# Level scores of two token tiles in one matrix product, odd tiles with their keys in reversed order

### Which function is being tuned?

```python
u = rmsnorm(h, g_mix); z = u @ w_in                 # 2048 x 7184
# 8 HGRN2 heads (dk = dv = 128) and 4 GLA heads (dk 128, dv 256), each:
#   S_t = diag(a_t) S_(t-1) + k_t v_t^T ;  o_t = S_t^T q_t
b = jnp.cumsum(log_a)                               # within a chunk
decay = jnp.exp(jnp.where(causal, b[t] - b[s], -jnp.inf))
scores = jnp.einsum('bhtc,bhsc,bhtsc->bhts', q, k, decay)
o = jnp.einsum('bhts,bhsv->bhtv', scores, v) + (q * exp(b)) @ state
# per-head rmsnorm, * silu(gate); then h += y @ w_out, the MLP, the gate, the final rmsnorm
```

### What does the change do?

The queries of two neighbouring tiles (even and odd) now meet one set of 128 stationary keys: the even tile's keys stand at their places in a block's left half, the odd tile's keys in reversed order, which puts them into the places that the even tile leaves free. So kl holds 256 columns instead of 512 and needs no zeros; a level is two products of 128 columns instead of four of 64. All that has keys of odd tiles on the partitions is reversed too: kk for the diagonal (`kk_back`), the cross product's keys (`kd_back`), the values ahead of their transposes (`zv_back`), and the masks, which GpSimd makes at the start. The write of kl becomes two instructions of 128 columns for each level. Level 2 leaves `early_scores` and is made at step 3 of the next unit's product (in the first head nine steps in: step 6 + 3).

```diff
@@ -59,6 +59,7 @@
 PART_AT = {1: (0, 0), 3: (0, 1), 5: (0, 2), 7: (0, 3), 8: (1, 0), 10: (1, 1), 12: (1, 2), 14: (1, 3)}
 BEHIND = 5
 FIRST_BANK = 6
+AFTER = 3
 
...
@@ -225,7 +226,10 @@
         kk = mx("kk", [P, S])
         b = mx("b", [P, S])
         tmp = mx("tmp", [P, 3, S])
-        kl = mx("kl", [P, 4, S])
+        kl = mx("kl", [P, 4, 256])
+        kk_back = mx("kk_back", [P, NT // 2, P])
+        kd_back = mx("kd_back", [P, P])
+        zv_back = mx("zv_back", [P, 2, NT // 2, P])
         ql = mx("ql", [P, 4, 256])
         conv_in = mx("conv_in", [P, CONV - 1 + S])
 
...
+        def tiles_of(t, odd):
+
+            return t.rearrange("q (a b c) -> q b a c", b=2, c=P)[:, odd, :, :]
+
+        def back(t):
+
+            return t[:, :, ::-1]
+
+        def left_of_tiles(t, lv, odd):
+
+            v = t.rearrange("q (a b n c) -> q b a n c", b=2, n=P // (2 << lv), c=2 << lv)[:, odd, :, :, 0:1 << lv]
+            return v[:, :, ::-1, ::-1] if odd else v
+
+        def packed(t, lv, odd):
+
+            v = t.rearrange("q (a n c) -> q a n c", n=P // (2 << lv), c=2 << lv)
+            return v[:, :, :, 1 << lv:2 << lv] if odd else v[:, :, :, 0:1 << lv]
...
@@ -1501,11 +1533,32 @@
                 v.wait_ge(sig_step, SIG_V * n)
                 v.tensor_scalar(ez[:], z, -EXP_MAX, None, ALU.max).then_inc(sig_step, 1)
 
-            def apply_silu(hd, what, j, z, scale=1.0):
+            def apply_silu(hd, what, j, z, scale=1.0, also=None):
 
                 refine_inverse(hd.sigmoid(what, j))
+                if also is not None:
+                    v.scalar_tensor_tensor(out=back(also), in0=tiles_of(z, 1), scalar=-scale, in1=tiles_of(inverse, 1),
+                                           op0=ALU.mult, op1=ALU.mult).then_inc(kk_turned, 1)
+                    v.wait_ge(kk_turned, hd.h + 1)
                 v.scalar_tensor_tensor(out=z, in0=z, scalar=-scale, in1=inverse, op0=ALU.mult, op1=ALU.mult)\
                     .then_inc(sig_step, 1)
+
+            def apply_values(hd, j):
+
+                refine_inverse(hd.sigmoid("conv", 2 + j))
+                z = zv[:, j, :]
+                v.scalar_tensor_tensor(out=back(zv_back[:, j, :, :]), in0=tiles_of(z, 1), scalar=-1.0,
+                                       in1=tiles_of(inverse, 1), op0=ALU.mult, op1=ALU.mult)
+                v.scalar_tensor_tensor(out=tiles_of(z, 0), in0=tiles_of(z, 0), scalar=-1.0, in1=tiles_of(inverse, 0),
+                                       op0=ALU.mult, op1=ALU.mult).then_inc(sig_step, 1)
+
+            def evacuate_values(unit, bk):
+
+                v.wait_ge(z_done, unit.u + 1)
+                ps = bank[unit.slot if bk is None else bk][:, :]
+                v.tensor_tensor(back(zv_back[:, 0, :, :]), tiles_of(ps, 1), tiles_of(rs_u[:, :], 1), ALU.mult)
+                v.tensor_tensor(tiles_of(zv[:, 0, :], 0), tiles_of(ps, 0), tiles_of(rs_u[:, :], 0), ALU.mult)\
+                    .then_inc(z_evac, 1)
 
             def forget_gate(hd, between=None):
 
@@ -1518,6 +1571,7 @@
                     between()
                 n = hd.sigmoid("key")
                 refine_inverse(n)
+                v.tensor_scalar(back(kk_back[:, :, :]), tiles_of(inverse, 1), minus_one_plus_lb[:, ds(hd.h, 1)], None, ALU.mult)
                 v.tensor_scalar(kk[:], inverse, minus_one_plus_lb[:, ds(hd.h, 1)], None, ALU.mult)\
                     .then_inc(sig_step, 1)
                 v.wait_ge(decay_act, hd.before(5, 3) + 5)
@@ -1565,7 +1619,9 @@
                     v.wait_ge(exp_ready, L + 1)
                     if lv >= 4:
                         v.wait_ge(scores_done, L - 3)
-                    v.tensor_tensor(left(kl[:, lv % 4, :], lv), left(kk[:, :], lv), left(d, lv), ALU.mult)
+                    for odd in range(2):
+                        v.tensor_tensor(packed(kl[:, lv % 4, :], lv, odd), left_of_tiles(kk[:, :], lv, odd),
+                                        left_of_tiles(d, lv, odd), ALU.mult)
                     v.tensor_tensor(halves(ql[:, lv % 4, :], lv), right(zq[:, :], lv), right(d, lv), ALU.mult)\
                         .then_inc(level_ready, 1)
@@ -1578,7 +1634,9 @@
             def cross_products(hd):
                 v.wait_ge(cross_exp, hd.H + 1)
                 kd, qd = tmp[:, 2, :], tmp[:, 0, :]
-                v.tensor_tensor(kd[:, 0:3 * P], kd[:, 0:3 * P], kk[:, 0:3 * P], ALU.mult)
+                v.tensor_tensor(tiles_of(kd, 0)[:, 0:2, :], tiles_of(kd, 0)[:, 0:2, :], tiles_of(kk[:, :], 0)[:, 0:2, :],
+                                ALU.mult)
+                v.tensor_tensor(kd_back[:, ::-1], row(kd, 1), row(kk, 1), ALU.mult)
                 v.tensor_tensor(row(kd, 3), row(kd, 3), row(kk, 0), ALU.mult)
                 v.tensor_tensor(qd[:, 0:2 * P], qd[:, 0:2 * P], zq[:, P:3 * P], ALU.mult)
@@ -1670,7 +1728,7 @@
                     alpha_in(hd)
                     conv(hd, 0, kk[:], hd.h + 4)
                     alpha_out(hd)
-                    apply_silu(hd, "conv", 0, kk[:])
+                    apply_silu(hd, "conv", 0, kk[:], also=kk_back[:, :, :])
                     evacuate(hd.unit(1), conv_in[:, CONV - 1:])
                 elif prev:
                     forget_gate(hd)
@@ -1701,10 +1759,10 @@
                 if hd.gla:
                     conv(hd, 2, zv[:, 0, :], hd.h * 2 + 8)
                     slot(4)
-                    apply_silu(hd, "conv", 2, zv[:, 0, :])
+                    apply_values(hd, 0)
                     evacuate(hd.unit(3), conv_in[:, CONV - 1:])
                 else:
-                    evacuate(hd.unit(2), zv[:, 0, :], None if prev else FIRST_BANK)
+                    evacuate_values(hd.unit(2), None if prev else FIRST_BANK)
                 if hd.gla:
                     conv(hd, 3, zv[:, 1, :], hd.h * 2 + 9)
                 else:
@@ -1713,7 +1771,7 @@
                     early_y()
                 place_early(hd)
                 if hd.gla:
-                    apply_silu(hd, "conv", 3, zv[:, 1, :])
+                    apply_values(hd, 1)
                 level_products(hd, range(EARLY + 1, LEVELS - 1))
                 if hd.gla:
                     evacuate(hd.unit(4), zg[:, 0, :])
@@ -2289,17 +2347,17 @@
                     pe.wait_ge(z_evac, hd.unit(1).u + 1)
                 pe.wait_ge(y_ready, hd.H)
                 for t in range(NT):
-                    last = pe.matmul(bank[2][:, t * P:(t + 1) * P], row(kk, t), row(zq, t), start=True, stop=True)
+                    last = pe.matmul(bank[2][:, t * P:(t + 1) * P], kk_back[:, t // 2, :] if t % 2 else row(kk, t), row(zq, t), start=True, stop=True)
                 last.then_inc(diag_done, 1)
-                for lv in range(EARLY):
+                for lv in range(EARLY - 1):
                     level_scores(hd, lv)
 
             def level_scores(hd, lv):
                 pe.wait_ge(level_ready, LEVELS * hd.H + lv + 1)
                 bk, at = LEVEL_AT[lv]
-                for t in range(NT):
-                    last = pe.matmul(bank[bk][:, at + t * 64:at + (t + 1) * 64], kl[:, lv % 4, t * P:(t + 1) * P],
-                                     ql[:, lv % 4, t * 64:(t + 1) * 64], start=True, stop=True)
+                for t in range(NT // 2):
+                    last = pe.matmul(bank[bk][:, at + t * P:at + (t + 1) * P], row(kl[:, lv % 4, :], t),
+                                     row(ql[:, lv % 4, :], t), start=True, stop=True)
                 last.then_inc(scores_done, 1)
 
             def late_scores(hd):
@@ -2314,7 +2372,7 @@
                 pe.matmul(bank[6][:, 2 * P:3 * P], row(kd, 0), row(qd, 0), start=True, stop=True)
                 pe.matmul(bank[6][:, 3 * P:4 * P], row(kd, 2), row(qd, 3), start=True, stop=True)
                 pe.matmul(bank[7][:, 0:2 * P], row(kd, 3), qd[:, P:3 * P], start=True, stop=True)
-                pe.matmul(bank[7][:, 2 * P:4 * P], row(kd, 1), qd[:, P:3 * P], start=True, stop=True)\
+                pe.matmul(bank[7][:, 2 * P:4 * P], kd_back[:, :], qd[:, P:3 * P], start=True, stop=True)\
                     .then_inc(cross_done, 1)
 
             def values(hd):
@@ -2325,7 +2383,8 @@
                     pe.wait_ge(z_evac, hd.unit(2).u + 1)
                 for v in range(hd.vt):
                     for t in range(NT):
-                        last = pe.transpose(bank[2 + v][:, t * P:(t + 1) * P], zv[:, v, t * P:(t + 1) * P], ident[:, :])
+                        last = pe.transpose(bank[2 + v][:, t * P:(t + 1) * P], zv_back[:, v, t // 2, :] if t % 2 else row(zv[:, v, :], t),
+                                            ident[:, :])
                 last.then_inc(vT_done, 1)
 
@@ -2393,7 +2452,8 @@
                 product(hd.unit(2), 0, FIRST_BANK)
                 product(hd.unit(3), hd.unit(3).u, hd.unit(3).slot, rows=range(SPLIT))
                 early_scores(hd)
-                product(hd.unit(3), hd.unit(3).u, hd.unit(3).slot, rows=range(SPLIT, KT))
```

(42 more changed lines are left out.)

### What does the profiler show before the change?

How to read it: one execution, slowest core, us unless ns; L and a number is a source line. 1 busy time by engine, 2 the same in 40 slices (tenths; PEclk the granted TensorE clock), 3 DMA queues, 4 the chain that set the end, 5 groups by cost and what they waited for, 6 DMA issues and landing times.

```text
span 2466.4 us, 35396 instructions
## 1 busy us (share of the span) xinstructions
PE 2434.6 (99%) x13711; PEld 2123.0 (86%) x13711; DVE 1925.5 (78%) x2378; ACT 1205.2 (49%) x1787; POOL 152.4 (6%) x152
## 2 busy tenths in 40 slices
PE   8999999999999999999999999999999999999997
PEld 7888888888888788999999999998888888888885
DVE  6766666688888535888888888899999999996456
ACT  6444444344544434566666666653333433345445
POOL 5111111111111000000000000000000000000111
PEclk9999999999999999999999999999999999999999
DMA  5323223332232533566666666696654665543322
GB/s 173 86 68 85 68 68 85 86 85 70 68 85 68 156 134 117 147 204 203 202 195 193 193 193 193 199 370 242 229 184 166 239 223 221 199 143 112 113 94 101
DMA packets 381406, 373.72 MB, mean 152 GB/s; under 512 B 5532, under 2 KB 311352, under 8 KB 379224
## 3 DMA queue, kind: packets, MB, share of 16 engines
q1 hardware_dynamic: 381008, 371.81, 47.3%
q10 hardware_dynamic: 264, 0.08, 0.0%
HBM read 304.76 MB, written 67.11 MB: 151 GB/s over the span
## 4 chain that ended last, share of the span: by engine, by line
PE 62%; DVE 3%; ACT 1%; issue 1%; DMA 0%; DVEq 0%; ACTq 0%
PE bank L2261 20%; PE bank L2262 20%; PE bank L2263 20%; DVE w_lo L2002 1%; DVE h L2048 0%; DVE w_lo L2139 0%; PE bank L2636 0%; DMA ring<-in_w_down 0%; PE bank L2534 0%; DVE gate_e L2165 0%; DVE h L2168 0%; PE bank L2338 0%; ACT gate_inv L1355 0%; ACT w_hi L1339 0%; DVE gate_e L2161 0%
## 5 line engine op out<-in xcount | busy, mean ns | idle before, releaser
L2261 PE MATMUL bank<-u_hi,w_hi 128*128 128x512 f32 x896 | 363.7, 406 | 0.0
L2263 PE MATMUL bank<-u_hi,w_lo 128*128 128x512 f32 x896 | 350.4, 391 | 0.0
L2261 PE MATMUL bank<-w_hi,forms 128*128 128x512 f32 x896 | 349.5, 390 | 0.7 <-DVE h L2048 0.7
L2262 PE MATMUL bank<-u_lo,w_hi 128*128 128x512 f32 x896 | 349.5, 390 | 0.0
L2263 PE MATMUL bank<-w_hi,forms 128*128 128x512 f32 x896 | 348.6, 389 | 0.0
L2262 PE MATMUL bank<-w_lo,forms 128*128 128x512 f32 x896 | 348.6, 389 | 0.0
L2261 PE MATMUL bank<-xs,w_hi 128*128 128x256 f32 x1024 | 290.5, 284 | 4.1 <-issue 4.1
L2262 PE MATMUL bank<-xs,w_hi 128*128 128x256 f32 x1024 | 290.3, 283 | 0.0
L2263 PE MATMUL bank<-xs,w_lo 128*128 128x256 f32 x1024 | 290.2, 283 | 0.0
L1275 ACT ACTIVATE w_hi<-ring 128x1024 fp32r<-128x1024 f32 x124 | 132.1, 1066 | 214.9 <-PE bank L2263 135.8
L1466 DVE TENSOR_TENSOR w_lo<-w_raw,w_hi 128x2048 fp32r<-128x2048 f32 x70 | 163.7, 2339 | 73.4 <-ACT w_hi L883 73.4
(11 more groups left out here) (304 smaller groups left out, 5370.5 us busy)
## 6 DMA issues: line engine op xcount, KB each, us to landing
w_raw<-in_w_in SPq DMA_DIRECT2D x56, 1024.0 KB, 5.6
forms_scratch<-stage SPq DMA_DIRECT2D x32, 1792.0 KB, 11.7
forms<-forms_scratch SPq DMA_DIRECT2D x56, 1024.0 KB, 8.1
ring<-in_w_down SPq DMA_DIRECT2D x39, 1024.0 KB, 5.1
w_raw<-in_w_up SPq DMA_DIRECT2D x32, 1024.0 KB, 7.9
raw<-in_w_up SPq DMA_DIRECT2D x32, 1024.0 KB, 7.5
w_raw<-in_w_down SPq DMA_DIRECT2D x25, 1024.0 KB, 5.2
ring<-in_w_pg SPq DMA_DIRECT2D x18, 1024.0 KB, 5.0
```

Source lines behind the costliest of these rows:

```text
L2261: pe.matmul(ps, whi, xhi, start=start, stop=False, skip_group_check=shared)
L2262: pe.matmul(ps, whi, xlo, start=False, stop=False, skip_group_check=shared)
L2263: return pe.matmul(ps, wlo, xhi, start=False, stop=stop, skip_group_check=shared)
```

### How fast was the old version?

| | |
|---|---|
| time, median of 3 | 2468.24 us |
| time of the profiled execution | 2468.48 us |
| span of that execution | 2466.4 us |
| PE busy | 2434.6 us (99%) |
| PEld (weight load) busy | 2123.0 us (86%) |
| DVE (VectorE) busy | 1925.5 us (78%) |
| ACT (ScalarE) busy | 1205.2 us (49%) |
| PE in the chain that ended last | 62% of the span |
| granted TensorE clock, mean | 0.996 of full speed |

### What was expected?

TensorE was taken to set the time, if VectorE keeps up: 23 us from HGRN2 heads plus 6 us from GLA heads make 29 us, with a few 0.28 us waits some 31 us: 2437 us, 8 in 10 between 2429 and 2444.

### What happened to the run time?

Change in run time: -1.2%.

The changed kernel takes 2438.18 us, the median of four runs (2437.05 to 2438.51), against 2468.49 us for the kernel before, the median of four. The ratio is 0.9876, 95% interval 0.9859 to 0.9893: 30 us faster. The profiled execution took 2438.51 us.

What follows compares the result with a forecast made beforehand.

Steps and rivals of the forecast that it cites:

- The main cause: Score products of the heads: halved records at about 0.11 us each remove 2.9 us a head, 35 us in all.
- the move of level 2: Level 2 in the next unit removes a 0.28 us wait in some heads; one more switch gives about that back.
- the HGRN2 heads: In eight HGRN2 heads VectorE's added work fits into its idle time, so 8 x 2.9 = 23 us stay.
- the GLA term: Four GLA heads: TensorE waits about 1.5 us for next first weights; each head keeps 1.4 us, together 6 us.
- VectorE's added work: Second instruction for each kl, reversed key copies and split value writes give VectorE 1.1 to 1.9 us more a head.
- The way to the other side: Reversed VectorE accesses several times slower than 0.28 us; every head's products wait, time rises to about 2480 us; slower: chance 0.02.

### Why was the prediction right, and where it wasn't?

The forecast was 2437 us (2429 to 2444) and the kernel takes 2438.18 us, against 2468.49 us before. The main cause was right. That the total came so near is in part luck: the move of level 2 gave more than forecast and the first head less than nothing, so that the HGRN2 heads came to 24.0 us against 23, and the GLA term came out right by another mechanism than the one forecast.

**The cause of the gain: 336 of 672 score matmuls less, at an unchanged pace.** The prediction took the pace from the timeline, 0.108 us for a record with 64 columns and 0.111 us with 128, and got 2.9 us a head, 35 us in all. This held. With the wide products split again into narrow ones, and all else of the change left in, the kernel took 2464.97 us, 26.8 us more, and an HGRN2 head 55.73 us instead of 52.73: 3.0 us for 28 records, and 3.2 us in the first GLA head (80.94 us against 77.74). TensorE's busy time fell by 35.6 us, the span by 29.6 us: the last two GLA heads could hardly shorten.

**The move of level 2: mis-sized.** The prediction said that it removes a wait of 0.28 us in some heads and that a further switch from unit to scores gives as much back, so nothing was left. The HGRN2 heads got 3.47 us shorter, not 2.9. Going from before to the split products, which have the move but not the halving, an HGRN2 head fell from 56.20 to 55.73 us, so the move is worth 0.47 us with the old number of products. Both parts of the term were off. The profile counts the 0.28 us from the end of the record before; counted from start to start, that record began at about 279.55 us (277.93 + 15 x 0.108) and level 2 at 280.10, 0.44 us later than the pace of 0.11 us. And the switch costs next to nothing: in the GLA heads, which had no such wait, the heads with the move and with split products take 80.94 us against 80.91 before.

With the halved products and level 2 put back, the kernel took 2446.47 us and an HGRN2 head 54.12 us, so there the move is worth 1.39 us: TensorE is through levels 0 and 1 sooner, VectorE has level 2 no earlier, and TensorE stood 1.14 us in each head. What the prediction missed is that a faster consumer turns a small wait into a large one; the halving alone, in the old place, gives 56.20 - 54.12 = 2.1 us a head, and the two parts together 3.47 us. The HGRN2 intervals from the second head to the first GLA head gave 24.6 us where 23 us were forecast for all eight.

**VectorE's added work: mis-sized.** It was put at 1.1 to 1.9 us a head. VectorE's busy time grew by 1.5 us in the whole kernel, 0.1 us a head: the writes of kl are busy for 12.0 us more (52.9 to 64.9 us), but the writes of ql behind them for 14.5 us less (54.5 to 40.0 us). VectorE's round of a GLA head, which includes its waits for ScalarE, is 80.65 us with the additions and 80.19 us with all of them left out, 0.46 us a head. That the additions fit into the idle time of the HGRN2 heads held: from the second head to shortly before the end of the second GLA head (75 to 598 us) the view of waits lists none of TensorE.

**The GLA heads: right in sum by luck, wrong in mechanism.** The prediction read that VectorE works there without a pause, with 2.3 us of slack before the next head's first weights, and let each of four heads lose 1.5 us of 2.9, because TensorE comes earlier and VectorE's added work makes it later: 6 us stay. The four intervals gave 3.17, 2.58, 0.25 and 0.17 us, 6.2 us together. The loss is not the same in each head but grows, as a lag does: VectorE's round is 80.65 us, TensorE alone needs 77.74. VectorE is still 3.1 us ahead at the end of the first GLA head (5.7 us before the change), TensorE waits 0.33 us at the end of the second, and from then on VectorE's round sets the time. VectorE does pause, for ScalarE: 9.5 us in a round.

Nor is it the added work that does this: with all of VectorE's added instructions left out the last two GLA intervals still took 80.18 and 80.26 us (2434.71 us in all), so the additions cost them 0.5 to 0.6 us each. VectorE's own round, 80.2 us by that run and about 80.4 us by the trace of before (80.91 less the 0.49 us in which it waited for TensorE), had been hidden just below TensorE's 80.92. And with one tap of each convolution cut to 8 columns, VectorE work that has nothing to do with the change, the first three GLA intervals came to 77.74 us and the kernel to 2431.50 us.

**The first head: not in the sum.** Its interval came out 0.61 us longer (56.29 us against 55.68). TensorE waited 0.47 us and 0.90 us for VectorE among the late scores, and in this execution its granted clock then fell to half for about 3.4 us (below). In the run with the cut convolution, with nearly the same waits (0.42 and 0.90 us) and no such fall, the interval was 54.66 us. The 1.6 us between them are not a cost that the change has in every run. The waits themselves come from the faster products and not from VectorE's added work alone: they are gone with the products split again, and 0.2 and 0.8 us of them stay with the additions left out.

**The way to the other side** (reversed accesses several times slower, 2480 us) did not come: the reversed write of 256 value columns took 0.41 to 0.43 us, the plain one beside it 0.41 to 0.42 us, and in most levels the two writes of 128 columns of kl took about 0.4 us from start to start where one of 256 took 0.33.

### What carries over to other kernels?

When two engines' loops are nearly equally long, a cut in the busier one is worth only the difference; measure the other engine's round with its waits for the first one taken off (here 80.91 us less 0.49 us, against 80.92 us for TensorE), before pricing what a change adds to it. Slack at one point is not slack in every turn: if the rounds differ, it is used up once and then the slower loop rules. And where a stage is made faster, look at the waits just inside it, however small: 0.3 us of waiting before the third level's products became 1.1 us, and moving these products behind a few matmuls of the next unit took it away.

### What did the hardware show that was not expected?

In the profiled execution of the changed kernel the granted clock of TensorE fell to half after the two waits of the first head. Windows of 65 to 71.2 us (length, busy time and count of each engine, granted clock, share and rate of DMA):

```profile
65.00:67.80 2.80, 1.42 (x8) 1.04 (x8) 2.75 (x7) 0.50 (x2) 1.05 (x1) 1.00 1.00 272
67.80:68.50 0.70, 0.70 (x4) 0.70 (x5) 0.45 (x3) 0.22 (x1) 0.00 (x0) 0.63 0.00 0
68.60:71.20 2.60, 2.60 (x8) 2.07 (x7) 0.44 (x2) 2.02 (x8) 0.00 (x0) 0.50 0.00 0
```

TensorE was busy for 1.42 of the 2.80 us before. At 0.50, which is 1.2 GHz, the unit's matmuls started every 0.43 us instead of 0.23. In the execution in which one tap of each convolution was cut to 8 columns the same stretch has nearly the same waits (TensorE busy for 1.47 of 2.80 us) and stays at full clock:

```profile
68.60:71.20 2.60, 2.60 (x15) 2.21 (x14) 0.45 (x2) 2.01 (x8) 0.00 (x0) 1.00 0.00 0
```

With level 2 back between the units the clock fell at this place too (behind waits of 0.4 and 0.9 us), and with VectorE's added work left out (0.2 and 0.8 us) it did not. What decides stays open.

A second stretch at half clock stands in all six traced executions, behind the out projection, where TensorE pauses for 4.05 us. How far it reaches behind that pause differs, 3.0 to 6.0 us. Before the change and after it (same columns):

```profile
994.63:998.23 3.60, 3.60 (x17) 3.60 (x18) 3.22 (x4) 1.79 (x2) 0.00 (x0) 0.50 0.94 254
963.80:969.11 5.31, 5.31 (x25) 5.31 (x26) 3.23 (x4) 1.79 (x2) 0.00 (x0) 0.50 0.76 205
```

At half clock for 1.7 us longer TensorE loses about 0.9 us, an estimate from the two stretches: that much of the 1.4 us by which the part behind the heads came out longer.

The reversed copy of the GLA keys (256 columns, two inputs in SBUF) took 1.15 us, the reversed copy of the values, of the same size and operation, 0.42 us. The timeline shows GpSimd reading b at the same time:

```profile
629.59 2.70 POOL L875 TENSOR_TENSOR tmp<-b 128x512 f32<-128x512 f32 x2 [6.12 <-DVE b L1598]
629.98 1.41 DVE L1527 SCALAR_TENSOR_TENSOR y<-ez,y 128x512 f32<-128x512 f32 x1
631.43 1.15 DVE L1540 SCALAR_TENSOR_TENSOR kk_back<-kk,y 128x256 f32<-128x256 f32 x1
632.61 0.69 DVE L1543 SCALAR_TENSOR_TENSOR kk<-kk,y 128x512 f32<-128x512 f32 x1
```

The VectorE operations beside it are stretched (1.41 us for 512 columns, and 0.69 us for the same size right behind it). Before the change the write of kk stood in that place and took 1.41 us; now the copy takes the stretch and the write behind it runs in 0.69 us. From the refinement ahead of them to the evacuation behind them 3.48 us passed before and 3.94 us pass after, so the copy added 0.46 us and not 1.15. The Trainium skill, "SBUF — State Buffer", section "Who interferes with whom", says that a VectorE instruction with two inputs in SBUF and a GpSimd instruction that reads SBUF contend; these rows agree.
